# Feature-major products in the feed-forward and square-ReLU stages of a two-block network

## The edit

The first feed-forward starts from unscaled rows: `h` is transposed once (`h_t`, kept by feature in SBUF), each column chunk is multiplied by the gain (now one value per partition) and split. The row scale is found meanwhile, is spread over all partitions by a product of ones with a diagonal matrix (`scale_on_all_partitions`), and multiplies the gate result. The second product of that stage also has weights stationary; its result is added to `h_t`, scaled columns of which are the operand of the mixer at once, and `h` is turned back to rows later (`rows_again`). In the later feed-forward all but the first gate and up block, and in both square-ReLU stages all but the first block, have weights stationary with 256 tokens streaming, two results to a PSUM bank; their results are scaled along the free axis, split and used without a transpose. In the later feed-forward the remaining row-scale factor is put on the second product's result. Some fetches share one semaphore, and three gain rows are loaded later or not at all.

```diff
--- before.py
+++ after.py
...
-    def products_by_feature(blocks, epilogue):
+    def products_by_feature(blocks, operand, epilogue, tiles=ALL_TILES):
+        width = KEYS if META in tiles else SEQ
+        per = COLS // width
         for b in blocks:
-            held = [banks.take() for _ in range(b.n // P)]
             for j in range(b.pieces):
                 slot = (b.at + j) % SPLIT_SLOTS
-                for f, (bank, freed) in enumerate(held):
+                begun[0] = max(begun[0], b.at + j + 1)
+                advance()
+                for f in range(b.n // P):
+                    (bank, freed), i = held[f // per], f % per
                     cols = slice(f * P, (f + 1) * P)
-                    item = add("product", split=splits[b.at + j].on("dve"), bank_freed=freed if j == 0 else (), first=j == 0,
-                               still=[(w_hi[:, slot, i, cols], w_lo[:, slot, i, cols]) for i in range(PIECE_K)],
-                    if j == b.pieces - 1:
-                        epilogue(b, f, bank, item.on("pe"))
+                    item = add("product", split=splits[b.at + j].on("dve"), bank_freed=freed if j == i == 0 else (),
+                               first=j == i == 0, last=j == b.pieces - 1 and i == per - 1,
+                               to=bank[:, i * width:(i + 1) * width],
+                               still=[(w_hi[:, slot, c, cols], w_lo[:, slot, c, cols]) for c in range(PIECE_K)],
+                               moving=[(operand.hi[:, k, 0:width], operand.lo[:, k, 0:width]) for k in ks],
+                               ready=[[m for t in tiles for m in operand.ready[t, k]] for k in ks])
+                    if j == b.pieces - 1 and i == per - 1:
+                        epilogue(b, f // per, bank, item.on("pe"))
                     if f % 2:
                         tick()
+                for t in tiles:
+                    operand.free[t] = (item.on("pe"),)
                 release(item)
-                for t in ALL_TILES:
-                    x_t.free[t] = (item.on("pe"),)
...
-    def pre_norm_whole(t, gain, units=0):
...
+    def operand_of_columns(k, gain_i, ready):
+        item = add("columns_split", source=h_t[:, k, :], gain=first_gains[:, gain_i, k:k + 1], hi=x_t.hi[:, k, :],
+                   lo=x_t.lo[:, k, :], ready=(ready, first_gain_marks[gain_i]),
+                   operand_freed=tuple(m for t in ALL_TILES for m in x_t.free.get(t, ())))
+        for t in ALL_TILES:
+            x_t.ready[t, k] = (item.on("dve"),)
+    def row_scale(t, marks):
         n = ROWS[t]
         r = stat()[0:n, :]
-        x_t.forget(t)
-        sums = [square_sum(h[t][0:n, s], h_ready[t][i]) for i, s in enumerate(HALVES)]
-        p, _ = rsqrt_of_halves(r, sums, EPS)
-        marks = [add("rows_scaled", to=row[t][0:n, s], rows=h[t][0:n, s], scale=r, gain=gain.ap(n, i * COLS, COLS),
-                     ready=(p, gain.mark())).on("dve") for i, s in enumerate(HALVES)]
-        gain.done(marks[1])
-        defer(lambda: turn_row(t, marks), units)
+        sums = [square_sum(h[t][0:n, s], marks[i]) for i, s in enumerate(HALVES)]
+        p, x_t.mean[t] = rsqrt_of_halves(r, sums, EPS)
+        x_t.scale[t] = (r, p)
+        return sums[1][1]
+    def scale_on_all_partitions(to, tiles=ALL_TILES):
+        bank, freed = banks.take()
+        tmp, tmp_freed = temps.take()
+        parts = [(bank[:, FIRST_TOKEN[t]:FIRST_TOKEN[t] + ROWS[t]], tmp[0:ROWS[t], FIRST_TOKEN[t]:FIRST_TOKEN[t] + ROWS[t]],
+                  x_t.scale[t], ROWS[t]) for t in tiles]
+        item = add("spread_scale", parts=parts, freed=tmp_freed, bank_freed=freed, to=to, source=bank[:, 0:to.shape[1]])
+        temps.give(tmp, item.on("pe"))
+        banks.give(bank, item.on("act"))
+        return item.on("act")
...
     def glu(name, region, then):
...
+        def spread():
+            scale_ready[0] = scale_on_all_partitions(scale_t[:, :], TILES)
...
+                if t == 1:
+                    defer(spread, 1)
...
+        def hidden_by_feature(b, g, bank, mark):
+            if b.name[0] == "gate":
+                buf, freed = temps.take()
+                item = add("gate_silu", to=two_results(buf[:, :]), source=two_results(bank[:, :]), scale=scales,
+                           ready=(mark, scale_ready[0]), freed=freed)
+                held[g] = (buf, item.on("act"))
+                banks.give(bank, ("gate_scaled", item.n + 1))
+                return
+            buf, a = held.pop(g)
+            k = b.name[1] * (COLS // P) + 2 * g
+            item = add("gated_up", kept=two_results(buf[:, :]), source=two_results(bank[:, :]), ready=(mark, a),
+                       hi=hid.hi[:, k:k + 2, :], lo=hid.lo[:, k:k + 2, :], fresh=fresh)
+            banks.give(bank, ("up_times_gate", item.n + 1))
+            temps.give(buf, item.on("dve"))
+            for t in TILES:
+                hid.ready[t, k] = hid.ready[t, k + 1] = (item.on("dve"),)
+        products(stages[name + "_in"][:2], lambda b: (x_t, 0), hidden, tail=0)
+        products_by_feature(stages[name + "_in"][2:], x_t, hidden_by_feature, TILES)
...
         def residual(b, t, bank, mark):
+            c = b.c0
+            scale, scaled = half_scale[t]
+            v = add("add_half", to=h[t][:, c:c + b.n], source=bank[:, 0:b.n], scale=scale, ready=(mark, scaled)).on("dve")
...
     add("identity")
-    pre = Gain(0, 3)
-    pre_norm_whole(0, pre)
-    pre_norm_whole(1, pre)
+    def turn_columns(t, c0, chunks):
+        n = ROWS[t]
+        bank, freed = banks.take()
+        item = add("turn_columns", turns=[(bank[:, i * n:(i + 1) * n], h[t][0:n, (c0 + i) * P:(c0 + i + 1) * P])
+                                          for i in range(chunks)],
+                   rows_ready=(h_ready[t][0],), bank_freed=freed,
+                   to=h_t[:, c0:c0 + chunks, FIRST_TOKEN[t]:FIRST_TOKEN[t] + n],
+                   source=bank[:, 0:chunks * n].rearrange("p (c n) -> p c n", n=n))
+        banks.give(bank, item.on("dve"))
+        return item.on("dve")
+    turn_columns(0, 0, 4)
+    turn_columns(1, 0, 4)
+    mark = turn_columns(META, 0, KC)
     split_next()
-    pre_norm_whole(META, pre)
-    flush()
+    for k in range(0, 4):
+        operand_of_columns(k, 0, mark)
+    turn_columns(0, 4, 4)
+    mark = turn_columns(1, 4, 4)
+    for k in range(4, KC):
+        operand_of_columns(k, 0, mark)
+    split_next()
+    for t in ALL_TILES:
+        row_scale(t, h_ready[t])
+    def spread_first():
+        scale_t_ready[0] = scale_on_all_partitions(scale_t[:, :])
+    defer(spread_first, 4)
...
-    products_by_feature(stages["ffn1_in"], hidden_by_feature)
-    add_half("ffn1", hid, lambda t: pre_norm(t, mix_pre, META))
+    products_by_feature(stages["ffn1_in"], x_t, hidden_by_feature)
+    waiting = []
+    h_back = {t: [] for t in ALL_TILES}
+    def rows_again(t):
+        n = ROWS[t]
+        for half in range(2):
+            bank, freed = banks.take()
+            item = add("lift", turns=[(bank[0:n, i * P:(i + 1) * P],
+                                       h_t[:, 4 * half + i, FIRST_TOKEN[t]:FIRST_TOKEN[t] + n]) for i in range(4)],
+                       evicts=[(h[t][0:n, HALVES[half]], bank[0:n, :], 1.0)], rows_ready=(h_t_ready[KC - 1],),
+                       bank_freed=freed, freed=row_free[t])
+            banks.give(bank, item.on("act"))
+            h_back[t].append(item.on("act"))
+        h_t_free[:] = [item.on("pe")]
+    def find_scale(t):
+        if t == META:
+            stage_begins()
+        row_free[0 if t == META else t] = (row_scale(t, h_back[t]),)
+    def residual_by_feature(b, f, bank, mark):
+        k = b.name[1] * (COLS // P) + f
+        if k == 4:
+            stage_ends()
+        tmp, freed = temps.take()
+        item = add("residual", source=bank[:, 0:KEYS], scale=scale_t[:, :], part=tmp[:, 0:KEYS], to=h_t[:, k, :],
+                   ready=(mark,), freed=freed)
+        banks.give(bank, ("residual_read", item.n + 1))
+        temps.give(tmp, item.on("dve"))
+        h_t_ready[k] = item.on("dve")
+        waiting.append(k)
+        if len(waiting) == 2 or k == KC - 1:
+            for k in [waiting.pop(0) for _ in range(len(waiting) - (k < KC - 1))]:
+                operand_of_columns(k, 1, h_t_ready[k])
+        if k == KC - 1:
+            for t in ALL_TILES:
+                defer(lambda t=t: rows_again(t), 7 if t < META else 8)
+                defer(lambda t=t: find_scale(t), 7 if t < META else 8)
+    products_by_feature(stages["ffn1_out"], hid, residual_by_feature)
...
-        products(stages["mlp_in", i], lambda b: (x_t, 0), hidden)
+            if t == 1:
+                defer(spread, 1)
+        def hidden_by_feature(b, g, bank, mark):
+            buf, freed = temps.take()
+            k = b.name[1] * (COLS // P) + 2 * g
+            item = add("relu2_by_feature", kept=two_results(buf[:, :]), source=two_results(bank[:, :]), scale=scales,
```

(124 more changed lines are left out.)

122 lines of the change are left out of this document (65 added, 57 removed).

## The computation

```python
def first_block(...):                      # h: 16 + 256 tokens x 1024
    h = h + 0.5 * swiglu(rms_norm(h, ffn1_norm), ffn1_w_in, ffn1_w_out)
    h = h + token_mixer(rms_norm(h, mix_norm), ...)
    h = h + 0.5 * swiglu(rms_norm(h, ffn2_norm), ffn2_w_in, ffn2_w_out)   # the 256 tokens alone are kept
def swiglu(h, w_in, w_out):                # w_in 1024 x 5632, w_out 2816 x 1024
    gate, up = split(h @ w_in, 2)
    return (silu(gate) * up) @ w_out
def second_block(...):                     # twice, with another mixer each time
    h = h + rms_norm(mixer(rms_norm(h, g_mix_pre)), g_mix_post)
    f = square(relu(rms_norm(h, g_ffn_pre) @ w_up)) @ w_down              # 1024 x 4096, 4096 x 1024
    h = h + rms_norm(f, g_ffn_post)
    h = h + rms_norm(sigmoid(rms_norm(h, g_ple_pre) @ w_gate + b) * (p @ w_proj), g_ple_post)
```

## Where the time went without the edit

| | |
|---|---|
| time, median of three runs (range) | 1353.66 us (1351.81 to 1354.97) |
| profiled execution, its time / its span | 1355.34 us / 1353.6 us |
| TensorE busy / weight loads | 1295.3 us (96%) / 1037.5 us (77%) |
| VectorE / ScalarE / GpSimd busy | 785.7 us (58%) / 650.1 us (48%) / 61.4 us (5%) |
| mean granted TensorE clock | 0.98 of full speed |
| chain of waits, by engine | TensorE 83%, VectorE 8%, ScalarE 4%, issue 3% |
| first product starts | 18.39 us into the span |
| TensorE busy from 248 to 257 us (end of the first feed-forward, start of the mixer) | 6.31 of 9 us, granted clock 0.94 |
| four transposes between two products on the chain of waits (at 477.17 us) | 0.44 us |

### One profiled run, no edit

How to read it: one execution, slowest core, us unless ns; L and a number is a source line. 1 busy time by engine, 2 the same in 40 slices (tenths; PEclk the granted TensorE clock), 3 DMA queues, 4 the chain that set the end, 5 groups by cost and what they waited for, 6 DMA issues and landing times.

```text
span 1353.6 us, 16487 instructions
## 1 busy us (share of the span) xinstructions
PE 1295.3 (96%) x6399; PEld 1037.5 (77%) x6399; DVE 785.7 (58%) x1191; ACT 650.1 (48%) x1015; POOL 61.4 (5%) x100
## 2 busy tenths in 40 slices
PE   6999999999999999999999999999799999999997
PEld 5999967657678788888787888887576677888875
DVE  5465442457766665545566765446766657655456
ACT  5454331445455455434565555444475436554434
POOL 2000000112100000000100000002000000000000
PEclk9999999999999999999999999999899889999999
DMA  8465443435234467646554755555462316646542
GB/s 274 134 225 171 140 156 93 144 111 172 78 110 140 142 209 213 185 153 217 173 189 161 232 172 171 187 188 161 153 221 91 119 47 203 185 133 218 193 135 85
DMA packets 112831, 219.42 MB, mean 162 GB/s; under 512 B 7283, under 2 KB 12419, under 8 KB 112625
## 3 DMA queue, kind: packets, MB, share of 16 engines
q1 hardware_dynamic: 111536, 215.67, 49.5%
q0 software_dynamic: 1216, 2.70, 1.2%
HBM read 217.26 MB, written 1.08 MB: 161 GB/s over the span
## 4 chain that ended last, share of the span: by engine, by line
PE 83%; DVE 8%; ACT 4%; issue 3%; POOL 0%; DMA 0%; DVEq 0%; SPq 0%; POOLq 0%; ACTq 0%
PE bank L1526 26%; PE bank L1528 26%; PE bank L1527 26%; PE bank L1537 4%; DVE weights_lo L1795 2%; ACT weights_hi L1637 1%; ACT squares L1656 1%; ACT prob L1768 1%; DVE stats L2083 1%; PE bank L1612 1%; ACT prob L1707 1%; DMA h<-in_x 0%; DVE h L1827 0%; DVE diff L2095 0%; DVE row L1813 0%
## 5 line engine op out<-in xcount | busy, mean ns | idle before, releaser
L1795 DVE TENSOR_TENSOR weights_lo<-weights_raw,weights_hi 128x1024 fp32r<-128x1024 f32 (+1 forms) x396 | 470.9, 1197 | 376.4 <-ACT weights_hi L1637 375.4
L1637 ACT ACTIVATE weights_hi<-weights_raw 128x1024 fp32r<-128x1024 f32 (+1 forms) x396 | 406.9, 1036 | 388.9 <-PE bank L1528 342.1
L1526 PE MATMUL bank<-weights_hi,x_t_hi 128*128 128x512 f32 (+3 forms) x968 | 391.1, 404 | 25.5 <-DVE weights_lo L1795 20.9
L1527 PE MATMUL bank<-weights_lo,x_t_hi 128*128 128x512 f32 (+3 forms) x968 | 379.9, 392 | 0.0
L1528 PE MATMUL bank<-weights_hi,x_t_lo 128*128 128x512 f32 (+3 forms) x968 | 379.5, 392 | 0.0
L1526 PEld LDWEIGHTS bank<-weights_hi,x_t_hi 128*128 128x128 f32 (+1 forms) x968 | 182.7, 189 | 75.2 <-DVE weights_lo L1795 24.7
L1528 PEld LDWEIGHTS bank<-weights_hi,x_t_lo 128*128 128x128 f32 (+1 forms) x968 | 182.3, 188 | 42.5 <-issue 0.3
L1527 PEld LDWEIGHTS bank<-weights_lo,x_t_hi 128*128 128x128 f32 (+1 forms) x968 | 182.7, 189 | 36.1 <-issue 0.3
L1526 PE MATMUL bank<-x_t_hi,weights_hi 128*128 128x272 f32 x352 | 103.0, 293 | 2.0 <-DVE x_t_lo L1799 2.0
L1528 PE MATMUL bank<-x_t_hi,weights_lo 128*128 128x272 f32 x352 | 103.0, 292 | 0.0
L1527 PE MATMUL bank<-x_t_lo,weights_hi 128*128 128x272 f32 x352 | 102.4, 291 | 0.0
(11 more groups left out here) (279 smaller groups left out, 1222.7 us busy)
## 6 DMA issues: line engine op xcount, KB each, us to landing
weights_raw<-in_ffn_w_in SPq DMA_DIRECT2D x80, 512.0 KB, 4.6
weights_raw<-in_f_w_up SPq DMA_DIRECT2D x64, 512.0 KB, 3.9
weights_raw<-in_f_w_down SPq DMA_DIRECT2D x64, 512.0 KB, 3.6
weights_raw<-in_ffn_w_out SPq DMA_DIRECT2D x44, 512.0 KB, 4.5
weights_raw<-in_w_in SPq DMA_DIRECT2D x32, 512.0 KB, 3.7
weights_raw<-in_b_w_qkv SPq DMA_DIRECT2D x24, 512.0 KB, 4.3
weights_raw<-in_a_w_in SPq DMA_DIRECT2D x16, 512.0 KB, 5.2
weights_raw<-in_ple_w_gate SPq DMA_DIRECT2D x16, 512.0 KB, 3.5
```

The lines of the kernel that those rows point to most:

```text
L1526: pe.matmul(it.to, sh, mh, start=it.first and i == 0, stop=False)
L1527: pe.matmul(it.to, sh, ml, start=False, stop=False)
L1637: act.activation(it.hi, it.source, ACT.Copy).then_inc(signal["split.act"], 1)
L1795: dve.tensor_tensor(it.lo, it.source, it.hi.bitcast(F32), ALU.subtract).then_inc(signal["split.dve"], 1)
```

## Timing with the edit

Run time went down by 0.86%.

The changed kernel takes 1341.26 us (median of 8 runs, 1336.49 to 1349.29) against 1353.57 us for the kernel before on the same chip: ratio 0.9914, 95% interval 0.989 to 0.9938. It is faster by about 12 us, where 40 were forecast. The execution that the profile shows took 1345.63 us, 4.4 above this median.

A forecast was written before the change was run, and what follows sets the result against it. TensorE, busy for 96% of the span, was taken to bound the kernel, so the sum is one of its issue times: 25 + 9 + 5 + 3 - 2 = 40 us less, predicting 1313.5 us, between 1304 and 1324.

The forecast's parts named there:

- Spreading the scales over the partitions costs short waits, 2 us in all.: In the stages that spread row scales over the partitions: short waits, a cost of 2 us in all.
- Second product of the first feed-forward, 25 us less: 396 products at 0.231 us, about 91.5 us, become 528 of 272 columns at 0.126 us, 66.7 us: 25 us less.
- The boundary behind it, 3 us less: Behind the first feed-forward: the boundary with 2.7 us of idle TensorE should close, 3 us less.
- The later feed-forward and the square-ReLU stages, 9 us less: 256-column products cost 2.7 and twice 2.4 us more; dropped transposes give back 4 and twice 6.2 us: net 9 less.
- The start, 5 us less: Transposes no longer wait for square sum, root and gain: first product near 13 us rather than 18.4, 5 less.
- The named way to end slower, banks held back by a longer chain behind each block of the new form: Longer VectorE and ScalarE chain holds banks back, 2 us at each of 26 blocks: about 1366 us; chance of slower 0.03.

## Looking back

### Why the prediction was wrong

The direction was right and the size was not: 40 us were forecast, 12 came. The main cause is the waits of TensorE for the four spreads of the row scales over the partitions. With the spreads left out (a row of ones in their place) the kernel took 1315.8 us, 26 us less by the ratios (0.9723 against 0.9914 of the kernel before), which is inside the forecast range of 1304 to 1324. The other terms of the forecast, 42 us, then came to 38 (1353.6 to 1315.8 us), with the start below its term and the second product above.

- **The step that failed: "Spreading the scales over the partitions costs short waits, 2 us in all."** It cost about 26. The forecast gives no reason for the 2 us. The spread's own work is a few short operations, but it is one step in every engine's order, and each engine takes its work in order. TensorE reaches its product of ones by diagonal while VectorE still has other work ahead of the diagonal. In the first feed-forward these were four weight splits (to 27.8 us), a wait of 5.5 us for the fetch of the attention sinks, and a fifth split: TensorE stood for 13.5 us; its granted clock fell to 0.50 (1.2 GHz) while it stood, and stayed there to 42 us. The fetch came late because GpSimd issued it at 27.0 us, behind the roots and the masks, where it was 17.5 us before. With the sinks moved behind the spread the wait fell to 8.8 us.
- In the three later stages TensorE waited 6.5 us in all for a split or an eviction ahead of the diagonals, which hangs on its own products by way of ScalarE. Behind each of these waits the granted clock was 0.50 for 3.4 us. The four waits are 20 us; half of 6.5 us behind the first one and of three times 3.4 us behind the others, an estimate of what the lower clock cost, are 8 more, against 26 measured in all. Where the whole step was put later, in the later feed-forward, its wait was 3.5 us instead of 2.9. With the diagonals made ahead and TensorE's part left behind, the three later waits were gone, the granted clock there was 1.00, and the kernel, with all its work, took 1325.2 us (ratio 0.9782, 0.9754 to 0.9809).
- The order rule can be read in the Trainium skill, "PSUM — Partial Sum Buffer", section "Engine vs sequencer instructions": the queues of ScalarE, VectorE and GpSimd are strictly first in, first out. The trace agrees: the diagonals started 12 us after the last root was ready (22.9 to 34.8 us), behind work that has nothing to do with them.
- **Second product of the first feed-forward, 25 us less: right.** The stage went from 93.54 to 66.22 us, 27.3 less, the transposes of the next stage that stood in it included. In the old form the 16 learned tokens took a full stream of 512 columns: without them the old kernel's stage took 62.26 us, 31.3 less.
- **The boundary behind it, 3 us less: the pause closed.** TensorE's products run on without a wait from the first feed-forward into the mixer, to 253.8 us, and the mixer's first products took 3.2 us less in the two profiles. The rest of the mixer took 2.6 us more, and no run separates the two.
- **The later feed-forward and the square-ReLU stages, 9 us less: right as streaming, lost as waits.** A 256-column product took 0.118 us, where 0.119 was read before the change. Without the spreads these three stages were 2.4, 4.2 and 3.1 us shorter than before, and with the diagonals made ahead 1.9, 4.5 and 3.9; in the changed kernel one was 2.8 longer and two were level. With the first feed-forward alone changed the kernel took 1339.8 us against 1341.3, so these parts of the change gain nothing that can be measured until the waits go.
- **The start, 5 us less: the first product came when it should, the gain did not last.** It started at 12.44 us (near 13 forecast, 18.39 before). Even without the spreads the first product's stage was then 4.3 us longer than before, so 1.7 us of 6 were left at its end: there TensorE waited 3.0 us for weight splits, and ScalarE had the sums of squares, 0.73 us each, ahead of them. An earlier start brings TensorE sooner to the next thing that isn't ready.
- **The named way to end slower, banks held back by a longer chain behind each block of the new form, did not occur:** no wait for a bank is among TensorE's long waits.
- What stays open: the stages that the change leaves alone took 6.1 us more in its profiled execution, 2.6 of them in the rest of the mixer and 3.1 in the second half of the attention's projections. The latter took between 83.0 and 86.9 us over the eight kernels profiled and the rest of the mixer between 126.7 and 129.3; none of the changes rewrites these stages, so this is not put down to the change. The kernel with the diagonals made ahead is 8 us slower, by the ratios, than the one without spreads. In its profile 6.3 us lie in the first product's stage, where TensorE waits 6.2 us for GpSimd's mask; no run takes that wait away.

### What to carry to other kernels

Cost a new step that crosses engines by its place in each engine's order, not by its durations: look at what the engine that feeds TensorE has ahead of it, fetches and work that itself waits for TensorE above all. Make the feeding half as early as its inputs allow, as a step of its own, and let TensorE's half follow when it is needed; where the whole step was put later, its wait stayed (2.9 and 3.5 us). Look also at what the new step pushes back: here the change put off a small fetch by 9.5 us, and VectorE then stood 5.5 us for it. Where few rows are stationary against a full stream, swap the operands.

### What the runs showed of the hardware that was not expected

- A product with 16 stationary columns and 512 streamed takes as long as one with 128: leaving 132 of them out saved 31.3 us, 0.237 us each, where a full one takes 0.231.
- The chain of waits put the 10 us before the first spread down to "issue" behind GpSimd's mask; the cause was VectorE's order, which only the timelines of the other engines showed.
- GpSimd's mask selection on 128 x 128 took 4.24 us beside four weight splits that VectorE had ready one behind the other, and ended 0.2 us after the last; the next, with no split beside it, took 0.29 us. In the changed kernel, beside four splits as close behind one another, the two took 0.74 and 1.16 us, and each ended about 0.15 us after the split that was running. The Trainium skill, "SBUF — State Buffer", section "SBUF: two separate sides", says that VectorE and GpSimd share a pair of ports as an exclusive lock when a VectorE operation has two inputs in SBUF and GpSimd reads there. The split has two such inputs, and the trace agrees in that each mask ended just behind a split; why one mask had to outlast four splits and the others one each, no run shows.
